# Streaming encoder layer on eight cores: row tiles placed between wide tiles, row sums in banks of their own, small work of the heads moved

## The edit

The order of the 44 tiles is a list of its own. The 16 tiles of the four row units, which stood in groups of eight (`q_m`, `q_a` 0), four (`g_b`) and four (`q_a` 1), now stand between the tiles of `v_a` 0 (with `g_b` and `q_m`), of `x_b` (with `q_a` 0) and of `k_a` 0 (with `q_a` 1). Sums of a row unit and of the wide unit around it are open at the same time, so `q_m`, `g_b` and `q_a` 1 take banks of the pair that scores use (`LO`, `HI`), and `q_a` 0 takes bank 1. Gelu is applied by ScalarE as it reads the bank. The heads' scores, turns, exponentials, probabilities and copies are hung on other tiles, with those of the last head behind the last values tile. The small tensors of masks and memory caches are loaded ahead of the third `v_a` 0 tile. Products and bytes stay the same.

```diff
@@ -87,17 +87,26 @@
 
 HG = HA // TILES_4
 FIRST_PIECES = G4
-UNITS = ([("v_m", 0, G4), ("k_m", 0, G4), ("v_a", 0, G4), ("q_m", 0, G4), ("q_a", 0, G4)]
+UNITS = ([("v_m", 0, G4), ("k_m", 0, G4), ("v_a", 0, G4), ("q_m", 0, G4), ("g_b", 0, G4)]
          + [("x_b", j, 1) for j in range(RT)]
-         + [("k_a", 0, G4), ("g_b", 0, G4), ("k_a", 1, G4), ("q_a", 1, G4), ("v_a", 1, G4), ("out", 0, KT)])
+         + [("q_a", 0, G4), ("k_a", 0, G4), ("q_a", 1, G4), ("k_a", 1, G4), ("v_a", 1, G4), ("out", 0, KT)])
 U = {(kind, i): u for u, (kind, i, _) in enumerate(UNITS)}
 U_OUT = U["out", 0]
-FIRST_TILE = [sum(n for _, _, n in UNITS[:u]) for u in range(len(UNITS) + 1)]
-TILES_X = FIRST_TILE[U_OUT]
-TILES_1 = FIRST_TILE[-1]
-STEPS_X = [(u, n) for u in range(U_OUT) for n in range(UNITS[u][2])]
+TILES_X = sum(n for _, _, n in UNITS[:U_OUT])
+TILES_1 = TILES_X + KT
+STEPS_X = [(U[kind, 0], n) for kind in ("v_m", "k_m") for n in range(G4)]
+STEPS_X += [(U[kind, 0], n) for n in range(G4 - 1) for kind in ("v_a", "g_b", "q_m")]
+STEPS_X += [(U[kind, 0], G4 - 1) for kind in ("v_a", "q_m", "g_b")]
+STEPS_X += [step for j in range(RT) for step in ((U["x_b", j], 0), (U["q_a", 0], j))]
+STEPS_X += [(U["k_a", 0], 0), (U["k_a", 0], 1), (U["q_a", 1], 0), (U["k_a", 0], 2), (U["q_a", 1], 1),
+            (U["k_a", 0], 3), (U["q_a", 1], 2), (U["q_a", 1], 3)]
+STEPS_X += [(U[kind, 1], n) for kind in ("k_a", "v_a") for n in range(G4)]
+TILE_AT = {step: c for c, step in enumerate(STEPS_X)}
+LAST_K, LAST_V = U["k_a", 1], U["v_a", 1]
+assert RT == G4 and sorted(STEPS_X) == sorted((u, n) for u in range(U_OUT) for n in range(UNITS[u][2]))
 
 BY_ROW = ("q_m", "g_b", "q_a")
...
@@ -114,12 +123,12 @@
 def bank_of(u, t):
 
     kind, i, _ = UNITS[u]
-    return {"v_m": t, "k_m": MT + t, "q_m": 0, "g_b": 0, "q_a": 1 - i, "x_b": (2 + i) % 4}.get(kind, t)
+    return {"v_m": t, "k_m": MT + t, "q_m": LO, "g_b": HI, "q_a": (1, LO)[i % 2], "x_b": (0, 2, 3, 0)[i % 4]}.get(kind, t)
 
 
 SUMS = [(u, t) for u in range(U_OUT) for t in range(token_tiles(u))]
...
@@ -128,10 +137,12 @@
 MEANS = ["mem"] + KEYS[:MT] + ["cols", "x"] + [("gate", j) for j in range(RT)] + KEYS[MT:]
 MEAN = {what: n for n, what in enumerate(MEANS)}
 
-TURNS = [("rows", U["q_m", 0]), ("rows", U["q_a", 0])] + [(what, a) for a in range(HM) for what in ("probs", "values")]
-TURNS += [("rows", U["g_b", 0])] + [(what, HM + h) for h in range(TILES_4) for what in ("probs", "values")]
-TURNS += [("rows", U["q_a", 1])] + [("probs", HM + TILES_4 + h) for h in range(TILES_4)]
-TURNS += [("values", HM + TILES_4 + h) for h in range(TILES_4)]
+TURNS = [("rows", U["q_m", 0]), ("rows", U["g_b", 0])]
+TURNS += [(what, a) for a in range(HM) for what in ("probs", "values")]
+TURNS += [("rows", U["q_a", 0]), ("rows", U["q_a", 1])]
+TURNS += [(what, HM + h) for h in range(TILES_4) for what in ("probs", "values")]
+TURNS += [("probs", HM + TILES_4 + h) for h in range(TILES_4 - 1)]
+TURNS += [("values", HM + TILES_4), ("probs", HM + HA - 1)] + [("values", HM + TILES_4 + h) for h in range(1, TILES_4)]
 TURN = {what: n for n, what in enumerate(TURNS)}
...
@@ -477,6 +489,11 @@
 
         def job_keys(a):
             return KEYS_M if a < HM else KEYS_A
+
+        def job_under(u, n):
+
+            a = HM + n - 1 if u == LAST_K and n else HM + TILES_4 - 1 + n if u == LAST_V else None
+            return a
...
@@ -557,14 +574,14 @@
                     some = slice(g * G4, (g + 1) * G4)
                     sp.dma_start(x[:, some, :], xT[:, some, :]).then_inc(x_in[g], 16)
                     load(6 + g)
-                for c in range(6 + KT // G4, FIRST_TILE[U["x_b", 0]]):
+                for c in range(6 + KT // G4, TILE_AT[U["v_a", 0], 2]):
                     load(c)
                 sp.dma_start(rg[:], rg_w).then_inc(rg_in, 16)
                 sp.dma_start(mem_k[:, :, N_MEM:], cache_mkT).then_inc(mem_k_in, 16)
                 sp.dma_start(mem_v[:, MT:, :], cache_mv).then_inc(mem_v_in, 16)
                 sp.dma_start(masked_m[:], mask_m).then_inc(masks_in, 16)
                 sp.dma_start(mask[:], mask_a).then_inc(masks_in, 16)
-                for c in range(FIRST_TILE[U["x_b", 0]], TILES_1):
+                for c in range(TILE_AT[U["v_a", 0], 2], TILES_1):
                     load(c)
                     if c == FIRST_IN[2]:
                         sp.dma_start(x_raw[:], x_own).then_inc(own_in, 16)
...
@@ -741,10 +760,15 @@
 
                 def turn_rows(u):
 
-                    pe.wait_ge(rows_normed, ROW_UNITS.index(u) + 1)
+                    if UNITS[u][0] == "g_b":
+                        pe.wait_ge(sum_read[HI], 1)
+                        rows = z_gelu
+                    else:
+                        pe.wait_ge(rows_normed, NORMED_ROWS.index(u) + 1)
+                        rows = z_rows
                     begin_turn(("rows", u))
                     for m in range(TILES_4):
-                        ins = nc.tensor.transpose(turn_bank[:, m * ROWS:(m + 1) * ROWS], z_rows[:, m * P:(m + 1) * P],
+                        ins = nc.tensor.transpose(turn_bank[:, m * ROWS:(m + 1) * ROWS], rows[:, m * P:(m + 1) * P],
                                                   eye(ROWS))
...
@@ -794,6 +820,9 @@
 
                     if BANK_USE[u, t]:
                         pe.wait_ge(sum_read[bank_of(u, t)], BANK_USE[u, t])
+                    if u == U["q_a", 1]:
+                        pe.wait_ge(logits_ready, HM)
+                        pe.wait_ge(gate_read, RT)
 
...
@@ -807,14 +836,14 @@
                         turn_keys(U["k_m", 0], sixth - 4)
                     if (kind, i, n, sixth) == ("v_a", 0, 3, 2):
                         stat_columns()
-                    if (kind, n, sixth) == ("q_m", 1, 0):
+                    if (kind, n, sixth) == ("q_m", 3, 0):
                         stat_x()
-                    if (kind, i, n, sixth) == ("q_a", 0, 3, 0):
+                    if (kind, i, sixth) == ("x_b", 0, 4):
                         turn_rows(U["q_m", 0])
-                    if (kind, i, sixth) == ("x_b", 0, 4):
-                        turn_rows(U["q_a", 0])
-                    j = u - 1 - U["x_b", 0]
-                    if 0 <= j < RT and n == 0:
+                    if (kind, i, sixth) == ("x_b", 1, 1):
+                        turn_rows(U["g_b", 0])
+                    j = i - 1 if kind == "x_b" else RT - 1 if (u, n) == (U["k_a", 0], 0) else -1
+                    if j >= 0:
                         if sixth == 0:
                             scores(j)
                         elif sixth == 3:
@@ -824,27 +853,25 @@
                             turn_probs(j)
                         elif sixth == 5:
                             values(j)
-                    first = HM + TILES_4 * (u == LAST_V)
-                    if u in (U["k_a", 1], LAST_V):
-                        if n == 0 and sixth < 4:
-                            turn_keys(U["k_a", int(u == LAST_V)], sixth)
-                        elif (n, sixth) == (0, 4):
-                            turn_rows(u - 1)
-                        if n < 3 and sixth == 5 or (n, sixth) == (3, 4):
-                            scores(first + n)
-                        if n and sixth == 2:
-                            turn_probs(first + n - 1)
-                    if u == U["k_a", 1] and n and sixth == (4 if n < 3 else 3):
-                        values(first + n - 1)
-                    if (kind, i, sixth) == ("q_a", 1, 0):
-                        if n == 1:
-                            turn_probs(HM + 3)
-                        elif n == 2:
-                            values(HM + 3)
+                    if (u, n, sixth) == (U["k_a", 0], 1, 4):
+                        turn_rows(U["q_a", 0])
+                    if u in (LAST_K, LAST_V):
+                        if (u, n, sixth) == (LAST_K, 1, 1):
+                            turn_rows(U["q_a", 1])
+                        a = job_under(u, n)
+                        if a is not None:
+                            if sixth == (1 if (u, n) == (LAST_V, 1) else 0):
+                                scores(a)
...
                     order = list(range(tokens))
-                    if n == 0 and u - 1 in ROW_UNITS and tokens == 4:
-                        order = order[1:] + order[:1]
+                    if (u, n) == (U["k_a", 0], 0):
+                        order = [2, 3, 0, 1]
...
@@ -954,26 +981,28 @@
                     ins.then_inc(tile_used, 1)
 
                 pe.wait_ge(consts, 1)
-                for u in range(U_OUT):
+                for u, n in STEPS_X:
                     if UNITS[u][0] == "x_b":
                         column_unit(u)
                     else:
-                        for n in range(G4):
-                            wide_tile(u, n)
+                        wide_tile(u, n)
 
 
                 for n, k in enumerate(OUT_ORDER):
                     if n == 0:
+                        scores(HM + HA - 1)
                         pe.wait_ge(gated_low, 1)
```

(202 more changed lines are left out.)

108 lines of the change are left out of this document (51 added, 57 removed).

## What the kernel has to compute

```python
z = rmsnorm(x, g_attn) @ w_in
q_a, k_a, v_a, q_m, x_b, g_b = split(z)          # 1024, 1024, 1024, 512, 512, 512 columns
q_a = rmsnorm(q_a per head); k_a = rmsnorm(k_a per head); q_m = rmsnorm(q_m per head)
mem_k, mem_v = split(rmsnorm(mem, g_mem) @ w_mem_kv); mem_k = rmsnorm(mem_k per head)
o_a = softmax_attend(q_a, k_a, v_a, rel_bias)     # band of 9 chunks, or past keys and own ones
o_m = softmax_attend(q_m, mem_k, mem_v, 0)
xc = causal_dwconv(x_b, past, conv_b_w, conv_b_b)
h  = rg_lru(xc, h0, ...)                          # two gates, then a scan over time
o_b = h * gelu(g_b)
x = x + concat(o_a, o_m, o_b) @ w_out
up = causal_dwconv(rmsnorm(x, g_ffn) @ w_up, ...); val, gt = split(up)
x = x + (gelu(gt) * val) @ w_down
```

## Where the time went without the edit

| | us |
|---|---|
| time, median of 3 | 880.42 (879.93 to 883.32) |
| profiled execution | 887.63 |
| its span, slowest core (3) | 885.8 |
| its span, quickest core (7) | 867.9 |
| TensorE busy, core 3 | 827.7 (93%) |
| VectorE busy | 644.3 (73%) |
| ScalarE busy | 574.3 (65%) |

### One profiled run, no edit

How to read it: one execution, slowest core, us unless ns; L and a number is a source line. 1 busy time by engine, 2 the same in 40 slices (tenths; PEclk the granted TensorE clock), 3 DMA queues, 4 the chain that set the end, 5 groups by cost and what they waited for, 6 DMA issues and landing times.

```text
span 885.8 us, 9687 instructions; the slowest of 8 cores (867.9 to 885.8 us)
## 1 busy us (share of the span) xinstructions
PE 827.7 (93%) x3672; PEld 556.8 (63%) x3672; DVE 644.3 (73%) x770; ACT 574.3 (65%) x640; POOL 37.0 (4%) x60
## 2 busy tenths in 40 slices
PE   4999947999999998998999999999999999999888
PEld 3888724777876865775655566666666655555444
DVE  4768346487345347236879899999999998988878
ACT  6676425487355255327677877877877787777764
POOL 2000100200000210100000000000000000000000
PEclk9999968999999998999999999999999999999999
DMA  8982659221343337976999999999999999999993
GB/s 234 331 307 95 126 185 315 91 96 48 108 156 136 112 114 227 344 262 226 309 336 333 338 342 337 328 338 340 343 327 337 344 337 327 342 342 338 330 344 141
DMA packets 34778, 229.53 MB, mean 259 GB/s; under 512 B 4516, under 2 KB 5076, under 8 KB 8164
## 3 DMA queue, kind: packets, MB, share of 16 engines
q1 hardware_dynamic: 32796, 223.97, 74.6%
q0 software_dynamic: 1936, 4.94, 2.6%
HBM read 227.37 MB, written 3.00 MB: 260 GB/s over the span
## 4 chain that ended last, share of the span: by engine, by line
PE 64%; DMA 18%; DVE 10%; ACT 5%; issue 3%; SPq 1%; ACTq 0%; DVEq 0%
PE sum L876 25%; PE sum L949 10%; DMA w_raw<-in_w_up 8%; DVE w_low L1483 6%; PE sum L953 5%; DMA w_raw<-in_w_down 4%; DMA w_raw<-in_w_wide 4%; ACT w_high L1050 3%; PE score_pair L1007 3%; PE score_pair L1002 3%; PE score_pair L1003 3%; PE mean_bank L1007 3%; PE mean_bank L1002 2%; PE mean_bank L1003 2%; DMA w_raw<-in_w_in 1%
## 5 line engine op out<-in xcount | busy, mean ns | idle before, releaser
L1483 DVE TENSOR_TENSOR w_low<-w_raw,w_high 128x2048 fp32r<-128x2048 f32 x203 | 461.8, 2289 | 134.6 <-ACT w_high L1050 132.4
L1050 ACT CAST w_high<-w_raw 128x2048 fp32r<-128x2048 f32 x203 | 382.6, 1907 | 113.0 <-PE sum L876 39.8
L876 PE MATMUL sum<-w_high,x_h 128*128 128x512 f32 (+1 forms) x320 | 130.9, 409 | 17.8 <-ACT w_high L1050 13.0
L876 PE MATMUL sum<-w_high,x_l 128*128 128x512 f32 (+1 forms) x320 | 127.5, 398 | 0.0
L876 PE MATMUL sum<-w_low,x_h 128*128 128x512 f32 (+1 forms) x320 | 83.3, 396 | 0.3 <-DVE w_low L1483 0.3
L876 PEld LDWEIGHTS sum<-w_high,x_h 128*128 128x128 f32 (+1 forms) x320 | 58.2, 182 | 36.0 <-issue 22.1
L1002 PE MATMUL mean_bank<-w_high,x_h 128*72 128x512 f32 x192 | 76.7, 399 | 0.1
L1003 PE MATMUL mean_bank<-w_high,x_l 128*72 128x512 f32 x192 | 76.3, 397 | 0.0
L1002 PE MATMUL score_pair<-w_high,x_h 128*72 128x512 f32 x192 | 76.0, 396 | 0.0
L1003 PE MATMUL score_pair<-w_high,x_l 128*72 128x512 f32 x192 | 75.2, 392 | 0.0
L876 PEld LDWEIGHTS sum<-w_high,x_l 128*128 128x128 f32 (+1 forms) x320 | 58.3, 182 | 16.1 <-issue 2.5
(11 more groups left out here) (221 smaller groups left out, 955.5 us busy)
## 6 DMA issues: line engine op xcount, KB each, us to landing
w_raw<-in_w_up SPq DMA_DIRECT2D x96, 1024.0 KB, 20.3
w_raw<-in_w_down SPq DMA_DIRECT2D x48, 1024.0 KB, 26.4
w_raw<-in_w_wide SPq DMA_DIRECT2D x39, 1024.0 KB, 6.7
w_raw<-in_w_out SPq DMA_DIRECT2D x16, 1024.0 KB, 11.3
x<-in_xT SPq DMA_DIRECT2D x4, 1024.0 KB, 12.1
w_raw<-in_w_in SPq DMA_DIRECT2D x4, 1024.0 KB, 12.3
mem<-in_memT SPq DMA_DIRECT2D x4, 512.0 KB, 7.4
bias<-skew POOLq DMA_DIRECT2D x8, 180.0 KB, 6.4
```

What stands on the lines that cost most here:

```text
L876: return mm(sum_bank(u, t)[0:ROWS if kind in BY_ROW else P, :], rows[:, G4 * n + k, some], w[:, k * WIDE:(k + 1) * WIDE], start=start, sto ...
L1050: nc.scalar.copy(high_of(c)[:], raw_of(c)[:]).then_inc(tile_high, 1)
L1483: vec.tensor_tensor(low_of(c)[:], raw_of(c)[:], high_of(c)[:].bitcast(F32), ALU.subtract).then_inc(tile_low, 1)
```

## Forecast, written ahead of the run

The prediction took TensorE to set the pace while tiles are wide and the loads while row tiles stand together. It summed 18.6 + 4 + 7 - 3, about 27 us, to a time of 853 us, range 845 to 866.

## Timing with the edit

Faster: a run takes 1.4% less time than it did.

The kernel after takes 869.08 us (868.49 to 871.37, 4 runs) against 881.10 us (879.93 to 883.32, 4 runs): ratio 0.9863, 95% interval 0.9839 to 0.9887. It is faster by 12 us, and 27 us were forecast. The profiled execution took 871.37 us; its slowest core is core 4.

A forecast was written before the change was run, and what follows sets the result against it.

The forecast's parts named there:

- The run of row tiles idles 18.6 us, nearly all of it comes back, and 4 us of low clock with it: Unbroken run of eight row tiles: TensorE waits for loads; nearly all 18.6 us idle and about 4 us low clock return.
- The stores meet other loads now, and keys are normalized directly ahead of their turns: 3 us lost: Skew stores meet loads of the last values tiles and first x_b tile; keys normalized directly ahead of turns: 3 us against.
- The two later groups of row tiles hold 10 us, 7 of which come back: Two later runs of row tiles: 2.4 and 4.8 us idle plus low clock, say 10 us, of which 7 return.
- the stall which the prediction feared at ten places with 3 us each: In-order ScalarE and VectorE queues delay casts behind heads' work; ten places stall 3 us each: 883 us; chance of slower 0.03.
- All of it reaches the end, as the feed-forward stage is bound by transfers: Feed-forward stage, transfer-bound (share 0.99 at 336 GB/s), starts sooner by what the stage ahead saves; all about 27 us count.

## Review

### Why the prediction had the direction right and the size wrong

The kernel gained 12 us where 27 were forecast. The main cause of the gain is the one forecast, in part; the main cause of the shortfall is that the idle time of the one worst core was taken as the price of the run of row tiles. In the kernel before, eight tiles of 72 rows stood in one run, each with under 3 us of matmuls for 1 MB, and TensorE waited for transfers; the whole change cut its idle time between 88 and 160 us from 11.7 to 4.1 us in the mean of the cores. With these eight tiles put back in a run, and everything else of the change kept, the kernel took 874.1 us, ratio 0.9943, against 869.1 us and 0.9863, and that idle time was 8.0 us: somewhat over half of the gain hangs on dealing them out. The rest of the gain is not split by a run of its own; the profile shows 3 us in the output projection, where the work of the last head stops TensorE for 1.2 us with no fall of the clock (2.5 us and a clock of 0.91 before).

1. *The run of row tiles idles 18.6 us, nearly all of it comes back, and 4 us of low clock with it.* This is the step that failed first, by its size: on the slowest core 10.4 us of idle time came back and some 2 us of clock. 18.6 us is what one core showed, the slowest, in an execution that took 887.6 us where the median was 880.4 (its whole stretch from 88 to 160 us holds 18.8 us). The eight cores had 5.9 to 18.8 us there, 11.7 us in the mean, four of them 5.9 to 9.4. A second thing lay on top of the run on the other four: the stores that spread the bias tables, issued at 95 us, met the loads of the run; on the worst core a weight tile that as a rule lands in 6.7 us took 16.9 us, and 5.8 us in the same window once the stores were moved. With these stores merely released at 61 us, the kernel before took 870.9 us (ratio 0.9912) and every core idled 6.7 to 10.1 us. The run itself was worth about 8 us; the other 5 to 11 us of the slow cores were the collision, which the new order of tiles did not remove: two cores still have 5 to 6 us of it. A cheaper way to nearly two thirds of the gain was open in the kernel before: moving three stores.

2. *The stores meet other loads now, and keys are normalized directly ahead of their turns: 3 us lost.* The first half was right in kind and too small for the core that counts. The stores go out at 107 us in the kernel after, one takes 28 us to land, and on two of eight cores (4 and 6, the slowest two) a row tile came late: ScalarE waited 7.67 us for it, VectorE stood behind ScalarE, and TensorE stood 5.78 us for the norm of the `q_m` rows that VectorE had queued behind that tile's low part. Releasing the stores at 61 us did nothing here (869.8 us), since the new order keeps the queues busy there too: five cores then idled 6.3 to 9.0 us in the stretch. Storing only the first pair of heads in the old place and the others from 139 to 163 us ended the wait on every core, and drew the cores together from 12.2 to 5.3 us in the profiled executions. The keys cost nothing that the profile shows.

3. *The two later groups of row tiles hold 10 us, 7 of which come back.* Idle time from 232 us to the output projection went from 7.4 to 6.2 us in the mean, and some 2 us of clock came back. The 10 us were read as the cost of the groups of tiles (2.4 and 4.8 us idle and 4 us of clock, which add to 11). But 4.8 of the 7.2 us of idle time was one stop at a turn of probabilities, which waited for VectorE and not for a tile; it is 2.5 us now. The waits at tiles did not shrink: 2.1 and 0.6 us before, 1.75 and 1.75 us after. A row tile gives the next tile 2.7 us of cover, and a cast of 1.9 us with a subtraction of 2.3 us behind it needs 4.2. The last tile of a unit waits for both parts ahead of its first product, so each place where a last tile follows a row tile costs 0.9 to 1.8 us; there are four of them now, two of them in these groups. That is the stall which the prediction feared at ten places with 3 us each, and it came at fewer and for less. Most of the falls of the clock went: some 16 matmuls at half clock on the slowest core before (0.91 and 0.83 in two windows of 20 us, 1.00 in the same windows after), and six after, in one short fall (0.91 from 340 to 360 us).

4. *Not in the sum: the stretch of the `x_b` tiles.* It idled 0.5 us and idles 4.7 us now, 4 us or more on every core, in five or six short stops of 0.4 to 2.0 us. The `q_a` tiles put there had been in the run before, so ScalarE has a cast and VectorE a low part more to make for each `x_b` tile. On the slowest core two stops of 0.6 us end with VectorE's `rec`, two of 0.4 and 0.5 us with a cast of ScalarE, and for the one of 2.0 us the profile names nothing. That they come from the added work is argued from the order of the queues, and was not tried.

5. *All of it reaches the end, as the feed-forward stage is bound by transfers.* The first half held. The slowest core starts the output projection 10.5 us sooner (399.2 to 388.7 us), and the end came 16.2 us sooner in the profiled executions, 12.0 us in the medians; and where, with these stores cut up as said in 2, the wait for a tile's low part was moved behind the tile's first high products, the projection started 6.5 us sooner and the cores ended 6.2 us sooner. That transfers bind the stage is not shown: in the window with a DMA share of 0.99, TensorE is busy for 97%.

The sum with the measured terms, slowest core to slowest core: idle time between 88 and 160 us -10.4 (18.8 to 8.4), the `x_b` stretch +3.5 (0.6 to 4.1), later -0.8 (7.6 to 6.8), together -7.7 us; the start of the output projection moved by -10.5 us. Between the two stand the clock, which gives about 4 us back (some 34 matmuls at half clock before and some 14 after, 0.2 us each), and 1.3 us lost at the last tile of memory values (a stop of 0.3 us before, 1.6 us after).

Two of these losses, the collision and the waits for low parts, are about half of what stood between the forecast and the result. With the stores by pairs and the wait for the low part moved behind the first high products, the kernel with the tiles dealt out took 856.6 us (ratio 0.9769, interval 0.9749 to 0.9788), each of the two edits worth about 7 us beside the other. Alone, moving the wait took the ratio to 0.9846 and the stores by pairs to 0.9854, which is within the intervals of the kernel after: with one of the two waits gone, much of the other still stood. By the ratio that is 20 us less than the kernel before, where 12 us came without the two edits and 27 us were forecast. What is left of small stops ahead of the output projection in that kernel are the 4.7 us between the `x_b` tiles, 2.5 us at one turn of probabilities and 1.6 us at one wide tile.

### What to carry to other kernels

An idle time read from the slowest core of one execution is a sum of what the code does on all cores and what hit that core; read the same window on the quickest core first, and take only what both show as the gain of a change in order. When loads are spread out, the rests in the DMA queues go, so other transfers that were parked next to a rest need a new place: cut them up and release each part when it is needed. Short tiles between long ones pay in full only if the tile behind them can start on its first part alone: wait for a second part where it is used, not at the head of the tile, and keep small work that TensorE needs out from behind a late tile's split in an in-order queue.

### What the hardware showed that was not expected

The same stores did not hit the same cores alike: in one execution of the kernel before, four cores idled 13.2 to 18.8 us in the stretch and four 5.9 to 9.4 us, though the first store went out at 95.0 us on the worst and at 93.7 us on one of the quick ones; and which cores are slow changes from one execution to the next (core 3 at 864.0 us and core 4 at 869.6 us in one run of the kernel after, 860.1 and 858.0 us in another).

A wait of 13 us costs more than itself. Timeline of TensorE in the kernel before, core 3:

```profile
128.52 0.67 PE L876 MATMUL sum<-w_high,x_h 128*72 128x512 f32 x1 [13.05 <-ACT w_high L1050]
128.99 0.63 PE L876 MATMUL sum<-w_high,x_l 128*72 128x512 f32 x1
129.41 0.63 PE L876 MATMUL sum<-w_high,x_h 128*72 128x512 f32 x1
```

TensorE came back at a granted clock of 0.50, 1.2 of 2.4 GHz: its first seven matmuls start 0.43 us apart where they start 0.23 us apart at full clock, 1.4 us in all. (The Trainium skill, TensorE: Matmul & The Clock Gate, section Wait — 56ns, not 53.3ns?, states 426.7 ns from start to start at 512 columns for the lower clock; the rows agree.)
